# Log decays as rows by DMA and scaled turned queries in a gated-delta chunk pipeline

### What is the reference?

```python
gc = jnp.cumsum(chunks(g), axis=-1)                      # log decay, summed along the chunk
decay = jnp.exp(jnp.where(causal, gc[..., :, None] - gc[..., None, :], -jnp.inf))
a = jnp.where(strict, jnp.einsum('bhnid,bhnjd->bhnij', kb, kc) * decay, 0.0)
t_inv = lax.linalg.triangular_solve(a + eye, ...)        # inverse of a unit lower triangle
qk = jnp.where(causal, jnp.einsum('bhnid,bhnjd->bhnij', qc, kc) * decay, 0.0)

def step(state, xs):
    qi, ki, ui, wi, gi, qki = xs
    v_new = ui - wi @ state
    o = (qi * jnp.exp(gi)[..., None]) @ state + qki @ v_new
    g_last = gi[..., -1:]
    state = state * jnp.exp(g_last)[..., None] + jnp.einsum(
        'bhcd,bhce->bhde', ki * jnp.exp(g_last - gi)[..., None], v_new)
    return state, o
```

### Which lines change?

Chunks 2 and 3 no longer get their rows of log decays by a matmul: all chunks' sums are also made once as 16 rows of 128, kept in DRAM, and loaded back by DMA, spread over all partitions, into the chunk's qgt buffer. The exponential of the rows is written to qgt, and VectorE multiplies the transposed queries, read from X, by it; that replaces the token-major scaling, its transposes and ScalarE's copy to qgt. X is then free for the query-key products only after that multiply. In chunks 0 and 1 keys are transposed and copied out ahead of queries.

```diff
@@ SyncE, and ScalarE at the end of a chunk's new_state
+                if n == 4:
+                    sp.wait_ge(*done("gr_out"))
+                    sp.dma_start(gr_dram, gr[:]).then_inc(gr_kept, 16)
...
+                    if c < 2:
+                        act.wait_ge(gr_kept, 16)
+                        act.dma_start(qgt[:, p].rearrange("p h t -> p (h t)"),
+                                      bc(gr_dram[HA * (c + 2):HA * (c + 3)].rearrange("(o h) t -> o (h t)", o=1), [P, HA * P]))\
+                            .then_inc(gr_landed, 16)
@@ ScalarE
             def decays(c):
                 p, X = c % 2, by_head(slot_banks(c % 2)[0])
-                act.wait_ge(S["gb_sums"], c + 1)
-                if c >= 2:
+                if c < 2:
+                    act.wait_ge(S["gb_sums"], c + 1)
+                    rows = X
+                else:
+                    act.wait_ge(gr_landed, 16 * (c - 1))
                     act.wait_ge(S["ona_l_out"], c - 1)
-                A(glx[:, c, 0:HA], X[:, :, P - 1], ACT.Exp).then_inc(S["dec_in"], 1)
+                    rows = qgt[:, p]
                 for h in range(HA):
-                    last = A(An[:, p, h], X[:, h], ACT.Abs, scale=-1.0, bias=gc[:, c, h:h + 1])
+                    last = A(An[:, p, h], rows[:, h], ACT.Abs, scale=-1.0, bias=gc[:, c, h:h + 1])
                 last.then_inc(S["dec_in"], 1)
-                act.wait_ge(S["dec_in"], 2 * c + 2)
+                act.wait_ge(S["dec_in"], 3 * c + 1)
+                A(qgt[:, p], rows, ACT.Exp).then_inc(S["dec_in"], 1)
+                act.wait_ge(S["dec_in"], 3 * c + 2)
+                A(glx[:, c, 0:HA], qgt[:, p, :, P - 1], ACT.Copy).then_inc(S["dec_in"], 1)
                 A(An[:, p], An[:, p], ACT.Exp, scale=-1.0).then_inc(S["dec_n"], 1)
...
-                if c < 2:
-                    act.wait_ge(S["q_scaled"], c + 1)
-                    for h in range(HA):
-                        last = A(sq_[p][:, h], tm[:, c, h * DA:(h + 1) * DA], ACT.Copy, scale=egc[:, c, h:h + 1])
-                    last.then_inc(S["qg_scaled"], 1)
...
-                    act.wait_ge(S["qg_turned"], c + 1)
-                    A(qgt[:, p], X, ACT.Copy).then_inc(S["qgt_out"], 1)
@@ VectorE
-                if stage == "decays" and c >= 2:
-                    v.wait_ge(S["q_scaled"], c + 1)
-                    TT(sq_[p][:], q, wide(egc[:, c]), ALU.mult).then_inc(S["qg_scaled"], 1)
-                elif stage == "products":
+                if stage == "products":
+                    v.wait_ge(S["dec_in"], 3 * c + 2)
+                    v.wait_ge(S["qt_out"], c + 1)
+                    TT(qgt[:, p], X, qgt[:, p], ALU.mult).then_inc(S["qg_ready"], 1)
                     v.wait_ge(S["kt_out"], c + 1)
                     v.wait_ge(S["kk_sums"], c + 1)
@@ TensorE
                 if stage == "sums":
-                    if c >= 2:
-                        pe.wait_ge(S["s_out"], c - 1)
...
-                    heads(X, [(lambda h: bc(gg[:, c, h:h + 1], [P, P]), lambda h: cf[:, K_TRI:K_TRI + P])])\
-                        .then_inc(S["gb_sums"], 1)
+                    if c < 2:
+                        heads(X, [(lambda h: bc(gg[:, c, h:h + 1], [P, P]), lambda h: cf[:, K_TRI:K_TRI + P])])\
+                            .then_inc(S["gb_sums"], 1)
                 elif stage == "turn":
-                    pe.wait_ge(S["q_scaled"], c + 1)
-                    pe.wait_ge(S["dec_in"], 2 * c + 2)
-                    turn_heads(X, part(0)).then_inc(S["q_turned"], 1)
-                    pe.wait_ge(S["k_scaled"], c + 1)
-                    if c >= 2:
+                    if c < 2:
+                        pe.wait_ge(S["k_scaled"], c + 1)
+                        turn_heads(Y, part(1)).then_inc(S["ktr_turned"], 1)
+                        pe.wait_ge(S["q_scaled"], c + 1)
+                        pe.wait_ge(S["dec_in"], 3 * c + 2)
+                        turn_heads(X, part(0)).then_inc(S["q_turned"], 1)
+                    else:
+                        pe.wait_ge(S["q_scaled"], c + 1)
+                        pe.wait_ge(S["s_out"], c - 1)
+                        turn_heads(X, part(0)).then_inc(S["q_turned"], 1)
+                        pe.wait_ge(S["k_scaled"], c + 1)
                         pe.wait_ge(S["on_gated"], c - 1)
-                    turn_heads(Y, part(1)).then_inc(S["ktr_turned"], 1)
+                        turn_heads(Y, part(1)).then_inc(S["ktr_turned"], 1)
                 elif stage == "products":
                     pe.wait_ge(S["kt_out"], c + 1)
                     heads(Y, [(lambda h: Em[:, p, h], lambda h: Em[:, p, h])]).then_inc(S["kk_sums"], 1)
+                    pe.wait_ge(S["qg_ready"], c + 1)
                     heads(X, [(lambda h: Em[:, p, h], lambda h: Dm[:, p, h])]).then_inc(S["qk_sums"], 1)
                 elif stage == "start":
                     pe.wait_ge(S["d_ready"], c + 1)
                     turn_heads(Y, [Dm[:, p, h] for h in range(HA)]).then_inc(S["e_turned"], 1)
-                    pe.wait_ge(S["qg_scaled"], c + 1)
-                    pe.wait_ge(S["qkt_ready"], c + 1)
-                    turn_heads(X, [sq_[p][:, h] for h in range(HA)]).then_inc(S["qg_turned"], 1)
                 elif stage.startswith("left"):
                     if lv == 1:
                         pe.wait_ge(S["e_out"], c + 1)
-                        pe.wait_ge(S["qgt_out"], c + 1)
+                        pe.wait_ge(S["qkt_ready"], c + 1)
```

More of the change, by code:

```diff
@@ L206, in hybrid_step @@
     qb_dram = nc.dram_tensor("qb_dram", [NS, WB], F32, kind="Internal").ap()
+    gr_dram = nc.dram_tensor("gr_dram", [NCH * HA, P], F32, kind="Internal").ap()
     xp, xs = x_prompt[0], x_sample.rearrange("b s d -> (b s) d")
@@ L321, in hybrid_step @@
         scr = at("scr", [3 * NS, CC], F32, r1 + 70144)
+        gr = at("gr", [NCH * HA, P], F32, r1 + 82208)
         rtmp = at("rtmp", [P, 2, SEQ], F32, r1 + 28672)
@@ L347, in hybrid_step @@
         ys = at("ys", [NS, DM], F32, r1 + 61568)
-        assert r1 + 82208 <= 229376, r1 + 82208
+        assert r1 + 82720 <= 229376, r1 + 82720
         ps = ctx.enter_context(nc.psum_tensor("ps", [P, 8 * 512], F32))
@@ L368, in hybrid_step @@
         (c_landed, x_landed0, x_landed1, x_landed2, x_landed3, x_landed4, pt_landed, st_landed, stored, stored_kv,
-         stored_cs, ht_kept, ht_landed, id_landed, wr_landed, qb_kept, qb_landed, qb_rest) = [sem(n) for n in (
+         stored_cs, ht_kept, ht_landed, id_landed, wr_landed, qb_kept, qb_landed, qb_rest, gr_kept, gr_landed) = [sem(n) for n in (
             "c_landed", "x_landed0", "x_landed1", "x_landed2", "x_landed3", "x_landed4", "pt_landed", "st_landed",
-            "stored", "stored_kv", "stored_cs", "ht_kept", "ht_landed", "id_landed", "wr_landed", "qb_kept", "qb_landed", "qb_rest")]
+            "stored", "stored_kv", "stored_cs", "ht_kept", "ht_landed", "id_landed", "wr_landed", "qb_kept", "qb_landed", "qb_rest", "gr_kept", "gr_landed")]
         x_landed = [x_landed0, x_landed1, x_landed2, x_landed3, x_landed4]
@@ L380, in hybrid_step @@
             pt_out att_pv onb_h_out onb_l_out sel_turned pv_done sq_out sq_red gb_sums
-            dec_in dec_n dec_t gl_out q_scaled qg_scaled k_scaled k_ready q_turned qt_out qg_turned
-            qgt_out ktr_turned kt_out kk_sums an_ready qk_sums qkt_ready eye_in d_ready e_turned e_out lv_q0 lv_q1 lv_q_out0 lv_q_out1
+            dec_in dec_n dec_t gl_out q_scaled qg_ready k_scaled k_ready q_turned qt_out
+            ktr_turned kt_out kk_sums an_ready qk_sums qkt_ready eye_in d_ready e_turned e_out lv_q0 lv_q1 lv_q_out0 lv_q_out1
             lv_e0 lv_e1 lv_e_out0 lv_e_out1 lv_d0 lv_d1 lv_d_out0 lv_d_out1 wt_sums wt_out vn_sums vn_new o_sums s_sums s_out osq_out on_ms on_root
@@ L390, in hybrid_step @@
         once = {
-            "vector": """fw_out scr_out masks_out rope_q ba_out sp_in gate_ready gc_out own_out z_out0 z_out1
+            "vector": """fw_out scr_out masks_out rope_q ba_out sp_in gate_ready gc_out gr_out own_out z_out0 z_out1
                 z_out2 z_out3 sm_kq sm_bc sm_dlt sm_oms sel_red bias_ready lg_biased row_sums den_out
@@ L794, in _ @@
                     g.wait_ge(S["q_turned"], c + 1)
-                    g.wait_ge(S["qg_scaled"], c + 1)
                     g.wait_ge(S["k_scaled"], c + 1)
@@ L1083, in _ @@
                 elif stage == "turn":
+                    if c < 2:
+                        act.wait_ge(S["ktr_turned"], c + 1)
+                        A(Em[:, p], Y, ACT.Copy).then_inc(S["kt_out"], 1)
                     act.wait_ge(S["q_turned"], c + 1)
                     A(Dm[:, p], X, ACT.Copy).then_inc(S["qt_out"], 1)
-                    act.wait_ge(S["ktr_turned"], c + 1)
-                    A(Em[:, p], Y, ACT.Copy).then_inc(S["kt_out"], 1)
+                    if c >= 2:
+                        act.wait_ge(S["ktr_turned"], c + 1)
+                        A(Em[:, p], Y, ACT.Copy).then_inc(S["kt_out"], 1)
                 elif stage == "products":
```

(13 more changed lines are left out.)

### What does the profiler show before the change?

The page is one execution under the profiler, slowest core; times in us unless marked ns, Lnnn a source line. Parts: engine busy times, 40 slices in busy tenths (PEclk is TensorE's granted clock), DMA queues, the critical chain, the costliest instruction groups (busy, mean ns, idle before and its releaser), DMA issues.

```text
span 958.9 us, 21255 instructions
## 1 busy us (share of the span) xinstructions
PE 931.3 (97%) x8658; PEld 877.0 (91%) x8658; DVE 514.8 (54%) x716; ACT 400.1 (42%) x694; POOL 237.0 (25%) x140
## 2 busy tenths in 40 slices
PE   6999999999997998999999999999999999999997
PEld 6999999998986776678899999999999999999997
DVE  5237598988887644332256657743443344334444
ACT  7435545556753455422222334422442145124433
POOL 2006975667779002000000004570000000000000
PEclk9999999999997999999999999999999999999999
DMA  8666696676686388679634942323333332253312
GB/s 251 175 229 209 206 305 191 194 221 194 202 261 195 100 253 275 217 239 294 198 89 133 284 119 82 107 79 102 89 88 89 98 98 88 88 150 113 94 37 89
DMA packets 184173, 156.50 MB, mean 163 GB/s; under 512 B 9217, under 2 KB 146123, under 8 KB 183702
## 3 DMA queue, kind: packets, MB, share of 16 engines
q1 hardware_dynamic: 165126, 141.33, 48.0%
q10 hardware_dynamic: 18968, 14.07, 4.8%
HBM read 146.51 MB, written 8.95 MB: 162 GB/s over the span
## 4 chain that ended last, share of the span: by engine, by line
PE 89%; DVE 4%; ACT 2%; POOL 2%; DMA 1%; issue 1%; SPq 1%; ACTq 0%; DVEq 0%
PE ps L462 72%; PE ps L2152 3%; PE ps L2161 3%; PE ps L2004 2%; PE ps L1823 2%; POOL ring L775 1%; PE ps L1971 1%; PE ps L2174 1%; PE ps L1994 1%; PE ps L2228 1%; DMA w_raw<-in_w_in 1%; PE ps L2181 1%; DVE lg L1277 1%; PE ps L1861 1%; DVE w_low L451 1%
## 5 line engine op out<-in xcount | busy, mean ns | idle before, releaser
L462 PE MATMUL ps<-xh,w_high 128*128 128x256 f32 x1216 | 256.8, 292 | 1.3 <-DVE w_low L451 0.9
L462 PE MATMUL ps<-xl,w_high 128*128 128x256 f32 x1216 | 245.4, 283 | 0.0
L462 PE MATMUL ps<-xh,w_low 128*128 128x256 f32 x1216 | 245.2, 283 | 0.0
L451 DVE TENSOR_TENSOR w_low<-w_raw,w_high 128x1024 fp32r<-128x1024 f32 x123 | 161.4, 1312 | 149.9 <-ACT w_high L446 149.6
L446 ACT ACTIVATE w_high<-w_raw 128x1024 fp32r<-128x1024 f32 x124 | 131.2, 1058 | 260.2 <-PE ps L462 258.8
L462 PEld LDWEIGHTS ps<-xh,w_high 128*128 128x128 f32 x1216 | 187.8, 189 | 17.9 <-issue 13.0
L462 PEld LDWEIGHTS ps<-xh,w_low 128*128 128x128 f32 x1216 | 189.1, 189 | 0.0
L462 PEld LDWEIGHTS ps<-xl,w_high 128*128 128x128 f32 x1216 | 189.0, 189 | 0.0
L775 POOL TENSOR_TENSOR ring<-ring,qb 128x1024 f32<-128x1024 f32 x64 | 153.0, 2414 | 109.0 <-DVE mtqk L1292 52.1
L462 PE MATMUL ps<-ml,w_high 128*128 128x256 f32 (+1 forms) x640 | 128.9, 283 | 0.0
L462 PE MATMUL ps<-mh,w_low 128*128 128x256 f32 (+1 forms) x640 | 128.9, 283 | 0.0
(11 more groups left out here) (378 smaller groups left out, 1117.6 us busy)
## 6 DMA issues: line engine op xcount, KB each, us to landing
ring<-in_cache_k SPq DMA_DIRECT2D x128, 256.0 KB, 3.2
ring<-in_cache_v SPq DMA_DIRECT2D x128, 256.0 KB, 3.5
w_raw<-in_w_in SPq DMA_DIRECT2D x66, 256.0 KB, 4.1
w_raw<-in_w_up SPq DMA_DIRECT2D x64, 256.0 KB, 3.1
w_raw<-in_w_down SPq DMA_DIRECT2D x64, 256.0 KB, 2.9
w_raw<-in_w_in ACTq DMA_DIRECT2D x24, 256.0 KB, 4.3
w_raw<-in_w_out SPq DMA_DIRECT2D x16, 256.0 KB, 3.3
ht_dram<-ht ACTq DMA_DIRECT2D x1, 2080.0 KB, 15.0
```

What stands on the lines that cost most here:

```text
L451: dve.tensor_tensor(w_low[:, u % 2], w_raw[:, u % 4], w_high[:, u % 2].bitcast(F32), ALU.subtract).then_inc(S_lo, 1)
L462: last = pe.matmul(out[:, a:b], w[:, u % 2, k, :], x[:, i, a:b], start=(first + i == 0 and w is w_high and x is rhs_h), stop=(first + i == ...
```

### How fast was the old version?

| what | value |
|---|---|
| time, median of 3 | 959.33 us (958.87 to 960.33) |
| span of the profiled execution | 958.9 us |
| TensorE matmuls busy | 931.3 us (97%) |
| VectorE / ScalarE / GpSimd busy | 514.8 / 400.1 / 237.0 us |
| chain of waits: TensorE's share | 89% |
| stretch of the delta stages | about 258 to 433 us |
| TensorE busy, 285 to 360 us | 69.22 of 75 us, granted clock 0.93 |
| TensorE busy, 360 to 390 us | 26.29 of 30 us, granted clock 1.00 |

### What happened to the run time?

Run time stayed within half a per cent, up by 0.36%.

The changed kernel took 963.40 us (median of 5 runs, 962.41 to 965.32) against 959.97 us (5 runs, 958.87 to 961.26) for the kernel before: a ratio of 1.0036, 95% interval 1.0024 to 1.0048. It is slower by about 3.4 us. The profiled executions differ by about as much: a span of 961.8 us after, 958.9 us before, with TensorE's matmuls busy for 930.3 instead of 931.3 us. So TensorE has less to do and waits more.

The account below looks back on a forecast made before the run. TensorE was taken to set the end almost throughout (97% busy, 89% of the chain of waits). 959.3 us plus 1.4 us lost minus 2.2 us gained gave 958.5 us, range 955.2 to 962.3 us.

Parts of the forecast that it names:

- TensorE would stand for the multiply in chunk 1, from 288.9 to about 295.3 us: Chunk 1: query-key products, issued at 288.00 before, wait for VectorE, which came to its product stage only at 294.48.
- Chunk 0 loses little that chunk 1's wait does not absorb: Chunk 0: its delay from the new wait mostly disappears in chunk 1's wait; no separate size given.
- Unbroken work behind the stand returns part of the delay, net loss 1.4 us: Chunk 1: Dm's turn ends near 302 instead of 299.35; unbroken work raises the low clock (0.65); net loss about 1.4 us.
- Gain of 2.2 us in chunks 2 and 3: Chunks 2 and 3: 0.95 us from chunk 2's sums, 1.2 us at chunk 3, about 2.2 us together.
- Turning the keys first hardly matters; the row loads land in time: Keys ahead of queries hardly matters; DMA loads land long before their use; no cost counted for either.
- The way to the other side: Chunk 1's longer stand holds the clock low longer, VectorE's multiply delays the key chain: 962 us; chance of slower 0.30.

Follow-up runs that it names:

- filler: Kernel whose multiply reads the copy Dm, with TensorE work of the removed size put back in chunks 2 and 3, read by nobody: 961.82 us against 959.80 us, 1.0023.

### Why was the prediction wrong?

The forecast was 958.5 us, no change that counts, from a net loss of 1.4 us in chunks 0 and 1 and a gain of 2.2 us in chunks 2 and 3. The kernel came out 0.36% slower, at 963.40 us against 959.97 us. The main cause is the multiply of the turned queries in chunks 0 and 1, with TensorE's wait for it: it stands at the head of VectorE's product stage, VectorE reaches that stage late, and TensorE must wait for it in order, ahead of work that used to fill that time. With that multiply and its wait left out in chunks 0 and 1 alone, the rest of the change measured 1.0006 (0.9996 to 1.0017); with chunks 0 and 1 alone changed the kernel took 963.54 us against 959.80 us, 1.0039 (1.0021 to 1.0056); and with the multiply cut to 0.15 us but its wait kept, still 1.0034 (1.0013 to 1.0054).

The length of the wait is not its price. With chunks 0 and 1 alone changed TensorE stood 2.15 and 5.95 us in the profiled execution, with the multiply cut to 0.15 us 1.58 and 5.94 us, and neither had lost more than 0.2 us by 312 us. The changed kernel stood 2.04 and 6.38 us and had lost 2.2 us; in its trace TensorE's clock fell behind the stand of chunk 0, and in the other two it did not.

- **TensorE would stand for the multiply in chunk 1, from 288.9 to about 295.3 us.** Right in kind and nearly in size: it stood 6.38 us, up to 296.56.
- **Chunk 0 loses little that chunk 1's wait does not absorb.** This step failed in the changed kernel's trace. In chunk 0 TensorE stood 2.04 us, because VectorE was held for 2.22 us in a small step beside a GpSimd product; the clock fell behind the stand (0.57 in the mean from 271 to 275 us, 1.00 before the change), and the turn of Dm came 2.64 us late. Chunk 1's wait took up the 2.01 us by which TensorE itself came late to it. It did not take up VectorE's lateness, which sets the end of the wait: the multiply took 0.68 us and the predicated copy 2.28 instead of 1.78 us, the key reductions behind them moved, and VectorE reached chunk 1's product stage at 295.83 instead of 294.48 us. The forecast had held that moment fixed. In the profiled execution with chunks 0 and 1 alone changed the step held: clock 1.00 from 271 to 275 us, VectorE at 294.07 us, 0.2 us lost. So it fails in some executions, and the forecast had no price for them.
- **Unbroken work behind the stand returns part of the delay, net loss 1.4 us.** Right in kind, mis-sized as a term. From 285 to 310 us the mean clock was 0.86, against 0.80 before the change, although the query-key products behind the stand took 2.07 us at half clock, 1.06 us before. In the changed kernel the turn of Dm ended near 303.8 us, not 302, and the lag left at 305 us was 2.3 us. By the timed runs chunks 0 and 1 cost about 3.7 us (963.54 against 959.80 us).
- **Gain of 2.2 us in chunks 2 and 3.** Mis-sized: in the trace 1.1 us by 383.6 us, and with chunks 2 and 3 alone changed the time did not move (1.0004, 0.9994 to 1.0013). At chunk 2's sums, counted in full, TensorE then waited 0.4 us for a load of cached values; the lag fell by 0.3 us there. At chunk 2's start ScalarE's copy of Em set the pace: the gap ahead of the first left product grew from 1.09 to 1.84 us. The work taken from TensorE had partly stood in time that it waited anyway.
- **Turning the keys first hardly matters; the row loads land in time.** Neither shows a cost: both are in the kernel without the multiply in chunks 0 and 1, at 1.0006.
- **The way to the other side** was named as a longer stand that holds the clock low and a delayed key chain, at 962 us. The delayed key chain is in the trace (1.35 us). The clock is not lower for longer in chunk 1; it is lost at two places that the prediction did not name, in chunk 0 and near 390 us.

Open is how the wait turns into 3.7 us in the timed runs. Times above 964 us come in 16 of the 45 runs of the kernels with the multiply in chunks 0 and 1 (by either source, cut or not) and in none of the 86 runs of the others, the kernel before among them. With the multiply cut to 0.15 us the four longest runs have a mean clock of 0.989 to 0.992, the six others 0.993 to 0.994. That points to the clock, but no run held the clock and kept the wait, so this is not shown.

Open, too, is the half clock near 390 us. It is in the profiles of the changed kernel and of the one whose multiply reads the copy. With the multiply cut the clock falls earlier, with a mean of 0.81 from 375 to 384 us, and with only chunks 0 and 1 changed, with only chunks 2 and 3 changed, or with no multiply in chunks 0 and 1 it falls at neither place. Every profile with the new chunks 2 and 3 and no filler has an idle time inside a group of left products there that the profile puts down to nothing it shows; it is 0.56 and 0.81 us in the two with the half clock at that place, and 0.29 to 0.43 us in the three others. A run in which TensorE did not wait, but the multiply read a copy in SBUF, kept a ratio of 1.0028; since that multiply can itself be held up behind GpSimd (2.88 instead of 0.68 us), it does not show what the wait alone costs.

### What carries over to other kernels?

A wait for an engine lasts as long as that engine's backlog, not as long as the instruction waited for: look where that engine is in its list at that moment (in chunk 1, 6 us of key reductions, small steps and a wait for GpSimd) before a busy engine is made to wait for it. What the wait then costs is another question: two traces with stands of 5.9 us lost at most 0.2 us, and one with a stand of 6.38 us and a fallen clock in chunk 0 lost 2.2 us. Work taken from the bottleneck's list pays only where it stood in the path; where the next instruction waits for another engine or for a load, it turns into idle time. And a later wait takes up the delay of the engine that waits (2.01 us here), not that of the engine waited for (1.35 us).

### What did the runs show of the hardware?

In chunks 0 and 1 of the two kernels whose multiply reads the copy, that VectorE multiply of 128x512 with both sources in SBUF took 0.68 us once, 1.37 us twice, and 2.88 us beside a GpSimd product of 2.42 us; with one source in PSUM it took 0.68 us with GpSimd at work. In chunk 0 of all eight traces a 128x32 step of VectorE (a copy, in the changed kernel a product) that takes about 0.2 us otherwise took 2.2 to 2.4 us beside a GpSimd product. That is where VectorE is late in chunk 0.

An idle time of TensorE of 2.04 us in chunk 0 was followed by a clock of 0.57 in the mean of the next 4 us in the changed kernel, while with chunks 0 and 1 alone changed an idle time of 2.15 us at the same place was followed by full clock (1.00 from 263 to 288 us): idle time of one size is not followed by the lower level in every execution. The Trainium skill, TensorE: Matmul & The Clock Gate, section "Part 1: The HAM clock gate", says of a kernel's first matmuls that how many of them run at the lower clock varies between runs of one kernel; these two traces show a difference of that kind in the middle of two kernels that are alike in chunks 0 and 1.
